# Eight weight slots in layer 1 of a two-layer decoder trunk, the feed-forward norm behind its first gate unit, and the scaled residual written ahead of its square

### What does this kernel compute?

```python
def rms_norm(x, g):
    xf = x.astype(jnp.float32)
    y = xf * lax.rsqrt(jnp.mean(xf * xf, axis=-1, keepdims=True) + RMS_EPS)
    return (y * g.astype(jnp.float32)).astype(x.dtype)

def odd_mixer_prompt(h, w_in, pool_w, pool_scale, w_out):
    ...
    yc = pool_mix(upad, uc, jnp.arange(L), pool_w, pool_scale)
    ...
    yd = dilated_prompt(q, k, v)
    out = jnp.concatenate([yc, yd.reshape(bn, L, -1)], axis=-1) @ w_out
    ...

def cross_attn(h, mk, mv, w_q, w_o):
    bn, L, _ = h.shape
    q = (h @ w_q).reshape(bn, L, CA_HEADS, CA_HEAD_DIM)
    o, _ = attend(q, mk, mv, jnp.ones((L, mk.shape[1]), dtype=bool))
    return o.reshape(bn, L, -1) @ w_o

def swiglu(h, w_in, w_out):
    g, u = jnp.split(h @ w_in, 2, axis=-1)
    return (jax.nn.silu(g) * u) @ w_out

def reference(...):
    xp, xs = x_prompt, x_sample
    ...
    for l in range(DEPTH):
        hp = rms_norm(xp, norm_mix[l])
        ...
        xp = xp + op
        xs = xs + os_
        mk, mv = memory_kv(mem_prompt, norm_mem[l], w_ca_kv[l])
        ...
        xp = xp + cross_attn(rms_norm(xp, norm_ca[l]), mk, mv, w_ca_q[l], w_ca_o[l])
        xs = xs + cross_attn(rms_norm(xs, norm_ca[l]), cache_mem_k[l], cache_mem_v[l], w_ca_q[l], w_ca_o[l])
        xp = xp + swiglu(rms_norm(xp, norm_ffn[l]), w_ffn_in[l], w_ffn_out[l])
        xs = xs + swiglu(rms_norm(xs, norm_ffn[l]), w_ffn_in[l], w_ffn_out[l])
    ...
```

### Which lines change?

The diff does three things. Layer 1 gets a ring of eight slots, `w_wide`, beside the old one: from the fourth unit behind the dilated attention on, units are loaded there. It lies where buffers of earlier stages lay, so SyncE starts it when that attention's sample output is written. TensorE waits for a semaphore of each slot. Second, the sum of squares and the root of `ffn1` move behind the first gate unit, whose eviction is put off until `rs_q` is there, and its SiLU is issued by ScalarE in the norm's step. Third, in layer 1 ScalarE writes the scaled residual `hq` ahead of the square, and a semaphore of its own (`q_scaled`) lets TensorE's first query unit and first gate unit start on a chunk once it is scaled. The hunk that lists the new order of placing the buffers in SBUF is left out here.

```diff
--- before.py
+++ after.py
@@ -67,7 +67,7 @@
 TAIL_FROM, MID_FROM = 704, 352
 DIL_KEYS = 3 * P
 UNIT = CH * P
-RAW, RING = 3, 3
+RAW, RING, WIDE = 3, 3, 8
 LOOK = 2
 GAINS = ("mix0", "mix1", "ca0", "ca1", "mem0", "mem1", "ffn0", "ffn1", "final")
 SMALL = 6
@@ -118,7 +118,7 @@
         self.total, self.last, self.ready, self.c, self.n, self.l, self.i, self.g = total, last, ready, c, n, l, i, g
         self.kv, self.into, self.silu, self.t, self.job, self.pt = kv, into, silu, t, job, pt
         self.jobs = jobs
-        self.beside, self.pieces = None, 0
+        self.beside, self.pieces, self.scaled = None, 0, 0
         self.draw, self.mixes, self.turns, self.what, self.need = draw, mixes, turns, what, need
         self.name, self.done, self.added, self.group, self.by_chunk, self.put_off, self.late = name, done, added, group, by_chunk, put_off, late
 
@@ -367,6 +367,7 @@
             s = sc.lin("h" if l == 0 else "hq", tiles, "ca_q", ("ca_q", l, 0, n), first if n == 0 else None, n=n, l=l,
                        put_off=l == 1 and n == 0)
             if l == 1 and n == 0:
+                s.scaled = 1
                 sc.norm("ca1", [(0, QUERIES)], splits[-1], s)
             return sc.tiles
         need = {}
@@ -395,8 +396,12 @@
             hid = []
             for i in range(HID // halves):
                 n = hf * (HID // halves) + i
-                sc.lin("h" if l == 0 else "hq", tiles, "gate", ("ffn_in", l, 0, n), first if n == 0 else None, i=i, l=l,
-                       silu=sc.silu)
+                late = l == 1 and n == 0
+                s = sc.lin("h" if l == 0 else "hq", tiles, "gate", ("ffn_in", l, 0, n), first if n == 0 else None, i=i, l=l,
+                           silu=sc.silu, put_off=late)
+                if late:
+                    s.scaled = CH + 1
+                    sc.norm("ffn1", [(0, QUERIES)], splits[-1], s)
                 sc.lin("h" if l == 0 else "hq", tiles, "up", ("ffn_in", l, 1, n), None, 1, i=i, l=l, silu=sc.silu)
                 sc.silu += len(tiles)
                 hid.append((sc.splits, 0))
@@ -550,11 +555,11 @@
              7: [part(uc_turn, 0), part(uc_turn, 1)], 8: [part(uc_turn, 2)], 9: [part(uc_turn, 3)]}
     out = sc.paired_attention(jobs, fills, "dil", 1, 7, early)
     sc.ring(narrow=False)
+    sc.wide_from, sc.wide_free = len(sc.units) + RAW, out.splits[0] + 1
     ready = pool_ready + [(out.splits[0] + 1, sc.mix)] + [(0, 0)] * (PAIRS - 1)
     splits = residual("odd_out", 1, "gq", ready, "ca1")
     ready = ca(1, splits)
     splits = residual("ca_o", 1, "gq", ready, "ffn1")
-    sc.norm("ffn1", [(0, QUERIES)], splits[-1])
     splits = ffn(1, splits, "final")
     sc.norm("final", [(0, QUERIES)], splits[-1])
     sc.add("final")
@@ -593,6 +598,7 @@
     out += [("q0", [P, PAIRS, 3 * P + 4], F32, "conv", "att0b"), ("q0_pair", [P, 2, 2 * (SLOTS - 3 * P - 4)], F32, "conv", "att0b"), ("mask_d", [P, 4, 2 * P], F32, "conv", "att0b"),
             ("mask_a", [2 * A_QUERIES, A_BLOCKS, A_KEYS], F32, "conv", "att0b"), ("kt_swa", [P, P + 1], F32, "conv", "att0b"),
             ("vt_swa", [P, P + 1], F32, "conv", "att0b")]
+    out += [("w_wide", [P, WIDE, UNIT], F32, "out1", "ffn1")]
     for when, first, last, keys, turned in (("att0", "att0a", "att0b", SLOTS, 512), ("cross0", "cross0", "cross0", MEM, MEM),
                                             ("att1", "att1", "cross1", SLOTS, 512)):
         out += [(f"p_{when}", [P, PROBS, keys], F32, first, last), (f"pt_{when}", [P, 2, turned], F32, first, last),
@@ -680,7 +687,7 @@
         turn_bank, mix_bank = bank(TURN_BANK), bank(MIX_BANK)
         names = ("unit_hi", "unit_lo", "tile_done", "freed", "sums_read", "hi_ready", "lo_ready", "rooted", "rs_ready", "scored", "peaked",
                  "biased", "exped", "normed", "turned", "turned_in", "mixed", "mix_hi", "mixed_out", "gated",
-                 "bumped", "queried", "kept", "convolved", "sample_set", "dve_chain", "consts_set", "x_summed", "answered",
+                 "bumped", "queried", "kept", "convolved", "sample_set", "dve_chain", "consts_set", "x_summed", "q_scaled", "answered",
                  "compacted")
         sem = {n: ctx.enter_context(nc.semaphore(n)) for n in names}
         gate = ctx.enter_context(nc.semaphore("past_waits"))
@@ -688,7 +695,15 @@
         x_landed = [ctx.enter_context(nc.semaphore(f"x_landed{n}")) for n in range(CH)]
         loads = {n: ctx.enter_context(nc.semaphore(f"loaded_{n}")) for n in LOADS}
         stored = {n: ctx.enter_context(nc.semaphore(f"stored_{n}")) for n in ("k0", "k1", "v0", "v1", "mk", "mv", "other")}
+        wide_landed = [ctx.enter_context(nc.semaphore(f"wide_landed{i}")) for i in range(WIDE)]
         block = ctx.enter_context(nc.Block())
+
+        def raw_place(n):
+
+            if n < sc.wide_from:
+                return buf["w_raw"][:, n % RAW, :], landed[n % RAW], 16 * (n // RAW + 1), n - RAW
+            i = n - sc.wide_from
+            return buf["w_wide"][:, i % WIDE, :], wide_landed[i % WIDE], 16 * (i // WIDE + 1), n - WIDE if i >= WIDE else None
 
         acts = {"h": {"s": (buf["h_hi"], buf["h_lo"]), "r": (buf["hr_hi"], buf["hr_lo"]), "z": (buf["hz_hi"], buf["hz_lo"])}, "g": {"s": (buf["g_hi"], buf["g_lo"])},
                 "hq": {"s": (buf["hq"], None)}, "gq": {"s": (buf["gq"], None)},
@@ -874,12 +889,15 @@
                         x_in(chunk)
                     for name in CONSTS:
                         sp.dma_start(buf[name][:], dram[name]).then_inc(loads["consts"], 16)
-                if n >= RAW and sc.split_no[n - RAW] is not None:
-                    sp.wait_ge(sem["unit_lo"], sc.split_no[n - RAW] + 1)
-                elif n >= RAW:
-                    sp.wait_ge(sem["tile_done"], sc.unit_done[n - RAW])
-                sp.dma_start(buf["w_raw"][:, n % RAW, 0:P * nk],
-                             dram["w"][offset:offset + P * P * nk].rearrange("(p c) -> p c", p=P)).then_inc(landed[n % RAW], 16)
+                place, done, _, before = raw_place(n)
+                if n == sc.wide_from:
+                    sp.wait_ge(sem["lo_ready"], sc.wide_free)
+                if before is not None and before >= 0 and sc.split_no[before] is not None:
+                    sp.wait_ge(sem["unit_lo"], sc.split_no[before] + 1)
+                elif before is not None and before >= 0:
+                    sp.wait_ge(sem["tile_done"], sc.unit_done[before])
+                sp.dma_start(place[:, 0:P * nk],
+                             dram["w"][offset:offset + P * P * nk].rearrange("(p c) -> p c", p=P)).then_inc(done, 16)
                 offset += P * P * nk
 
             sp.dma_start(dram["conv_past_out"], dram["conv_past_row"]).then_inc(stored["other"], 16)
@@ -938,17 +956,19 @@
                         tile_free(group)
                     whole = sc.split_no[s.unit] is None
                     if t == 0 and whole:
-                        pe.wait_ge(landed[s.unit % RAW], 16 * (s.unit // RAW + 1))
+                        pe.wait_ge(raw_place(s.unit)[1], raw_place(s.unit)[2])
                     elif t == 0:
 
                         pe.wait_ge(sem["unit_lo"], sc.split_no[s.unit] + 1)
                     out = bank(group.bank, P, b - a)
-                    slot = s.unit % RAW if whole else sc.split_no[s.unit] % RING
+                    slot = None if whole else sc.split_no[s.unit] % RING
                     for k in range(s.nk):
                         kk = s.k0 + k
                         if s.ready and t == 0:
 
-                            splits, mixes = s.ready[kk]
+                            if s.scaled:
+                                pe.wait_ge(sem["q_scaled"], s.scaled + kk)
+                            splits, mixes = (0, 0) if s.scaled else s.ready[kk]
                             if mixes:
                                 pe.wait_ge(sem["mixed_out"], mixes)
                             if splits:
@@ -956,7 +976,8 @@
                         c = slice(P * k, P * k + P)
                         terms = [("w_raw", hi)] if whole else [("w_hi", hi), ("w_hi", lo), ("w_lo", hi)]
                         for i, (w, x) in enumerate(terms):
-                            mm = pe.matmul(out, buf[w][:, slot, c], x[:, kk, a:b], start=(kk == 0 and i == 0),
+                            block_ = raw_place(s.unit)[0][:, c] if whole else buf[w][:, slot, c]
+                            mm = pe.matmul(out, block_, x[:, kk, a:b], start=(kk == 0 and i == 0),
                                            stop=(kk == s.total - 1 and i == len(terms) - 1))
                     mm.then_inc(sem["tile_done"], 1)
 
@@ -1181,8 +1202,12 @@
                 w = P * units[n][2]
                 copy(buf["w_hi"][:, i % RING, 0:w], buf["w_raw"][:, n % RAW, 0:w]).then_inc(sem["unit_hi"], 1)
 
-            def square_and_scale(s, square, source_, hi, name):
-
+            def square_and_scale(s, square, source_, hi, name, scaled_first=False):
+
+                if scaled_first:
```

(15 more changed lines are left out.)

### Where does the old version spend its time?

How to read it: one execution, slowest core, us unless ns; L and a number is a source line. 1 busy time by engine, 2 the same in 40 slices (tenths; PEclk the granted TensorE clock), 3 DMA queues, 4 the chain that set the end, 5 groups by cost and what they waited for, 6 DMA issues and landing times.

```text
span 1430.7 us, 23660 instructions; the slowest of 8 cores (1417.9 to 1430.7 us)
## 1 busy us (share of the span) xinstructions
PE 1359.5 (95%) x9662; PEld 1296.2 (91%) x9662; DVE 497.7 (35%) x1329; ACT 435.3 (30%) x900; POOL 375.9 (26%) x172
## 2 busy tenths in 40 slices
PE   5999988999999999999999999999999999999997
PEld 5899986999997999999999999999998787899996
DVE  6655455352245361222211222222444433321211
ACT  7333333354233354322211222223333221221100
POOL 1212211347310347433333333334222000000000
PEclk9999998999999999999999999999999989899999
DMA  7311203226511227322222222222443045366774
GB/s 211 114 45 45 60 30 99 89 77 204 177 45 30 89 78 219 122 85 75 70 76 91 89 75 88 65 67 79 154 153 116 16 127 169 99 198 204 208 207 151
DMA packets 45448, 157.32 MB, mean 110 GB/s; under 512 B 5688, under 2 KB 9152, under 8 KB 43933
## 3 DMA queue, kind: packets, MB, share of 16 engines
q1 hardware_dynamic: 39100, 134.62, 30.9%
q10 hardware_dynamic: 6241, 21.20, 4.4%
HBM read 147.78 MB, written 8.05 MB: 109 GB/s over the span
## 4 chain that ended last, share of the span: by engine, by line
PE 76%; DVE 5%; DMA 2%; ACT 2%; issue 2%; POOL 1%; DVEq 0%; ACTq 0%
PE psum L959 67%; DMA w_raw<-in_w 2%; PE psum L1077 1%; PE psum L1033 1%; PE psum L1055 1%; PE psum L1016 1%; PE psum L1092 1%; PE psum L1044 1%; POOL w_lo L905 1%; PE psum L1143 1%; DVE p_att L1634 1%; PE psum L1128 0%; PE psum L1153 0%; DVE m_lo L1397 0%; DVE g_lo L1733 0%
## 5 line engine op out<-in xcount | busy, mean ns | idle before, releaser
L905 POOL TENSOR_TENSOR w_lo<-w_raw,w_hi 128x1024 fp32r<-128x1024 f32 (+1 forms) x162 | 375.0, 2318 | 736.5 <-ACT w_hi L1165 736.4
L959 PE MATMUL psum<-h_hi,w_hi 128*128 128x298 f32 (+3 forms) x1248 | 381.6, 306 | 2.7 <-DVE rs L1746 1.9
L959 PE MATMUL psum<-h_hi,w_lo 128*128 128x298 f32 (+3 forms) x1248 | 378.4, 303 | 0.0
L959 PE MATMUL psum<-h_lo,w_hi 128*128 128x298 f32 (+3 forms) x1248 | 378.0, 303 | 0.0
L959 PEld LDWEIGHTS psum<-h_hi,w_hi 128*128 128x128 f32 x1248 | 236.7, 190 | 4.4 <-DVE rs L1746 2.2
L959 PEld LDWEIGHTS psum<-h_hi,w_lo 128*128 128x128 f32 x1248 | 237.1, 190 | 0.6
L959 PEld LDWEIGHTS psum<-h_lo,w_hi 128*128 128x128 f32 x1248 | 236.9, 190 | 0.7
L1165 ACT ACTIVATE w_hi<-w_raw 128x1024 fp32r<-128x1024 f32 (+1 forms) x162 | 161.3, 998 | 158.3 <-PE psum L959 125.8
L959 PE MATMUL psum<-hq,w_raw 128*128 128x178 f32 x896 | 141.5, 317 | 4.9 <-DMA w_raw<-in_w 4.8
L959 PEld LDWEIGHTS psum<-hq,w_raw 128*128 128x128 f32 x896 | 137.3, 191 | 8.4 <-issue 4.1
L959 PE MATMUL psum<-hid_lo,w_hi 128*128 128x298 f32 x352 | 105.7, 300 | 0.0
(11 more groups left out here) (255 smaller groups left out, 1982.9 us busy)
## 6 DMA issues: line engine op xcount, KB each, us to landing
w_raw<-in_w SPq DMA_DIRECT2D x234, 512.0 KB, 3.9
xin<-in_x SPq DMA_DIRECT2D x8, 582.0 KB, 12.7
w_raw<-in_w SPq DMA_DIRECT2D x16, 192.0 KB, 2.4
w_raw<-in_w SPq DMA_DIRECT2D x8, 384.0 KB, 4.0
x<-in_x ACTq DMA_DIRECT2D x1, 2384.0 KB, 13.9
mem<-in_mem ACTq DMA_DIRECT2D x2, 1024.0 KB, 5.6
out_mk<-mk ACTq DMA_DIRECT2D x2, 1024.0 KB, 6.5
out_mv<-mv ACTq DMA_DIRECT2D x2, 1024.0 KB, 4.6
```

The source lines that it names most:

```text
L905: pool.tensor_tensor(buf["w_lo"][:, i % RING, 0:w], buf["w_raw"][:, n % RAW, 0:w], buf["w_hi"][:, i % RING, 0:w].bitcast(F32), ALU.subtrac ...
L959: mm = pe.matmul(out, buf[w][:, slot, c], x[:, kk, a:b], start=(kk == 0 and i == 0), stop=(kk == s.total - 1 and i == len(terms) - 1))
```

### How long did it take before?

| what | us |
|---|---|
| median of 3 runs | 1432.75 |
| lowest, highest | 1432.51, 1544.56 |
| the profiled execution's own time | 1432.49 |
| its span on the slowest core (core 1) | 1430.7 |
| spans of the eight cores | 1417.9 to 1430.7 |
| TensorE busy | 1359.5 (95%) |
| VectorE, ScalarE, GpSimd busy | 497.7, 435.3, 375.9 |

### What happened to the run time?

Faster: a run takes 0.75% less time than it did.

| | before | after |
|---|---|---|
| median of 20 runs each, us | 1443.08 | 1421.62 |
| lowest, us | 1429.96 | 1418.67 |
| ratio of the times | | 0.9925, 95% interval 0.9899 to 0.9950 |
| span of the slowest core in the profile, us | 1430.7 (core 1) | 1417.6 (core 3) |
| spans of the eight cores, us | 1417.9 to 1430.7 | 1414.3 to 1417.6 |

The kernel became 0.75% faster, about 10.7 us of 1432.75. Some executions on either side were disturbed, which lifts the median of before; the ratio leaves them out.

The account below looks back on a forecast made before the run. From the end of the layer-1 attention to the final norm TensorE was taken to set the time; 5.3 (weight waits) + 1 (clock) + 1.7 (norm) = 8 us on the slowest core, giving 1424.5 us, between 1417 and 1431.

Parts of the forecast that it names:

- Eight slots remove TensorE's waits for weights: End of layer-1 attention to final norm: wide ring removes five waits for weights, nearly all of 5.3 us gained.
- the clock behind the late load: Unit after the 9.68 us load took 4.33 us at clock 0.83; without the wait, 1 of 1.8 us gained.
- The late load in the cross attention: One load took 9.68 us against about 5 us of lead; 1 of the following unit's 1.8 us over counted.
- The norm behind the first gate unit: Feed-forward norm: removes the sum matmul's wait for ssum_q, 1.7 us gained; chunks 0 to 6 cover the last scaled chunk.
- The scale ahead of the square: Serves the norm's place at the first gate unit; worth nothing by itself elsewhere.
- The burst of eight loads sharing bandwidth: Ring start: 4.2 MB lands after 20 us, first wanted after about 8; costs 12 against 8 gained, 1437 us.

### Why the prediction named the right cause and sized it too small

**The main cause.** The kernel became 0.75% faster (ratio 0.9925, 0.9899 to 0.9950) because eight slots end the pauses in which TensorE stood before a weight unit that hadn't landed. With three slots a load was wanted 4.65 us after its issue in the median, where no load was late, and took 3.3 to 5.7 us; with eight it is wanted 16.75 us after. With the ring alone, the norm and the square put back, the kernel was 0.79% faster (0.9921, 0.9892 to 0.9951), and on the mean of eight cores the 44 gate and up units went from 109.90 to 106.48 us, the 24 `ffn_out` units from 56.34 to 53.42, the cross attention from 49.87 to 48.19: 8.0 us. Loading an eighth of each unit into the old three slots gave the same 106.48, 53.41 and 48.20 us, so it is the landing that cost the time and nothing else about the slots. With four slots and the rest of the change the gate and up units and `ffn_out` took what they take with eight (106.78 and 53.42 us), so four were enough there.

**Eight slots remove TensorE's waits for weights: right in kind, mis-sized.** This is the step that failed: the price of the waits. The prediction took 5.3 us, the idle time of the matmul rows before loads on the slowest core, and 1 us for the clock behind the late load, 6.3 us in all. That core lost 10.7 us by the stages, against the mean of the ring alone: 51.91 against 48.19 us in the cross attention, 111.43 against 106.48 in gate and up, 55.42 against 53.42 in `ffn_out`. The prediction also took a late load for a rare case, with about 5 us from issue to use. On that core 17 of the 68 units from the first gate unit on began late by 20 ns or more, and only four of these pauses stand among the waits of the matmul rows, with 3.4 of the 5.3 us. The loads behind those four, from the chain that ended last (core 1 of the kernel before; start, us from issue to landing):

```profile
1281.14 5.74 DMA w_raw<-in_w
...
1309.06 5.62 DMA w_raw<-in_w
...
1346.81 5.68 DMA w_raw<-in_w
...
1362.57 5.22 DMA w_raw<-in_w
```

The matmul rows show only the part of a pause that is longer than the overlap: records of 312 ns start about 151 ns apart, so each pause must first use up some 160 ns in which TensorE still counts as busy, and the first record or two behind a pause last up to 418 ns, which counts as busy too. The records of TensorE's weight loads last 189 ns at the same distance, so only some 40 ns can hide there, and their idle time shows nearly all of the loss. For the kernel before, core 1, from 1250 us on (busy us, mean ns, then idle us before):

```profile
L959 PE MATMUL psum<-hq,w_raw 128*128 128x178 f32 x704 | 108.6, 315 | 3.0 <-DMA w_raw<-in_w 2.9
L959 PEld LDWEIGHTS psum<-hq,w_raw 128*128 128x128 f32 x704 | 106.5, 189 | 5.0 <-DVE gate L1539 2.5 <-DVE val L1527 1.2 <-issue 0.8
L959 PE MATMUL psum<-hid,w_raw 128*128 128x178 f32 x352 | 55.0, 316 | 0.5 <-DMA w_raw<-in_w 0.5
L959 PEld LDWEIGHTS psum<-hid,w_raw 128*128 128x128 f32 x352 | 53.2, 189 | 2.1 <-DMA w_raw<-in_w 1.5 <-issue 0.2
```

and for the kernel after, core 3, from 1247 us on:

```profile
L980 PE MATMUL psum<-hq,w_wide 128*128 128x178 f32 x704 | 106.8, 313 | 0.0
L980 PEld LDWEIGHTS psum<-hq,w_wide 128*128 128x128 f32 x704 | 106.6, 189 | 0.0
L980 PE MATMUL psum<-hid,w_wide 128*128 128x178 f32 x352 | 53.4, 314 | 0.0
L980 PEld LDWEIGHTS psum<-hid,w_wide 128*128 128x128 f32 x352 | 53.3, 189 | 0.0
```

The matmuls' idle time is 3.5 us, the weight loads' 7.1 us, and the two stages lost 4.95 + 2.00 = 6.95 us. The busy time tells where the rest was: the weight loads are busy as long in either kernel, but the matmuls 1.8 + 1.6 = 3.4 us longer before, and with their 3.5 us of idle time that makes the 6.9 us. About half of the 3.4 us, 1.7, is the added length of the 22 records behind pauses. The releasers beside the weight loads ("gate", "val", "issue") are misleading: those engines' work was the same in the kernel with three slots and an eighth of each load, where this idle time is gone too. The Trainium skill, "Perfetto Trace Analysis", section "Identifying the Most-Contended Engine", says that the busy share of matmuls is not a good measure of how close TensorE is to its peak, and names the busy share of LDWEIGHTS (the weight loads) among what to use instead; this trace agrees, with 7.1 us of idle weight loads against 6.95 us lost, where the matmul rows showed 3.5.

**The late load in the cross attention: there, and dearer than counted.** One load took 9.68 us while 2 MB of cross-attention memory came in on ScalarE's queue. On that core TensorE waited 1.9 us for weights, and the next unit took 4.33 us in place of 2.5 at a granted clock of 0.83 over ten microseconds, that is partly at 1.2 GHz. The prediction counted 1 us of those 1.8; with eight slots that stretch is at 1.00, and the core's stage stands 3.7 us above that of the ring alone, so the clock gives back all 1.8.

Cores 1 and 2 had paid this (51.91 and 52.59 us, both at 0.83 from 1190 to 1200 us). Core 4 (51.85 us) waited 1.7 us for weights at a clock of 1.00, and its last 10 us of the stage ran at 0.60, where core 0 had 0.82; why the clock fell further there is not shown. The other five lost little (47.82 to 49.17 us). The load itself is as late with eight slots: beside the same memory loads two units took 9.67 and 8.49 us to land (core 3), and TensorE didn't wait for either.

In the Trainium skill, "DMA: Bandwidth & Descriptors", section "Issuing engines are not separate DMA queues", loads from different engines run on the same 16 DMA engines and interleave; the trace agrees, with 9.68 us in the kernel before against a median of 4.3 us in the feed-forward stretch, where no other load runs.

**The norm behind the first gate unit, 1.7 us: nearly right.** It was to remove TensorE's wait for the sum of squares there, and that wait is gone. On top of the ring it gives 183.90 - 181.79 = 2.1 us from the first `ca_o` unit to the last `ffn_out` unit. On three slots the same move gave 1.2 us by single traces, too little against the scatter of the cores to say whether loads took part of it back.

**The scale ahead of the square, nothing by itself: right.** It was to serve the first gate unit; with it undone, ring and norm kept, the same three stages took 181.81 us against 181.79, so it wasn't needed there either.

**The burst of eight loads sharing bandwidth, the way to 1437 us: it didn't happen.** From 1160 to 1170 us 322 GB/s came in at a DMA share of 1.01, and no wait for a weight load stood in the trace (core 3). The eight loads were issued from 1153.3 to 1158.9 us and landed one after another, the first 5.3 us after its issue and the eighth 11.7 us, at 1170.6 us, not together at the end. The loads kept ahead; in the feed-forward stretch the ring moved 215 GB/s, which is what TensorE takes.

**The sum.** Eight microseconds were forecast, about 10.7 measured, with an interval (7.2 to 14.5 us) that holds both, and the stages that the change touches account for 10.2 on the mean core: 8.0 from the ring, 2.1 from the norm, and 0.1 more in the cross attention. The slowest core gained more (spans 1430.7 to 1417.6 us), as core 1 had lost 10.7 us to loads against 8.0 on the mean core. The eight-core mean of the spans fell by 7.8 us only (1423.9 to 1416.1), because in these two executions TensorE reached the first `odd_out` unit 2.45 us later after than before (1151.36 against 1148.91). With three slots and an eighth of each load, where that part is as before, it was 1150.21 us; whether the change has a share in the 2.45 us is not shown.

### What carries over to other kernels?

Where TensorE streams matmuls back to back, size a wait by the idle time of its weight loads, or by the distance from unit to unit against an undisturbed unit, not by the idle time of the matmul rows: here the matmul rows showed half. Choose the depth of a ring by the slowest landing, not the median: with n slots a load has a little less than n - 1 unit times. Three slots left 4.65 us in the median against a worst landing of 5.7 us and cost 6.3 us over 68 units; four left 6.46 us at least against 6.1 us and cost nothing. Beyond that depth more slots gave nothing in the stages measured; four did what eight did.

### What did the runs show of the hardware that was not expected?

A core of this kernel moved 322 GB/s over ten microseconds with its DMA engines at a share of 1.01, with weights alone, while seven other cores ran the same program; with three slots no stretch of that length on core 1, begun at any whole microsecond, that held weights alone showed more than 233 GB/s, though 342 GB/s came in from 1187 to 1197 us beside the memory loads. The landing of a 512 KB load grew with the loads in flight, not with the slots: in the feed-forward stretch about two were in flight on the mean and three at most with three, four and eight slots alike, and the median was 4.3, 4.7 and 4.7 us; of the eight issued within 5.6 us at the start of the ring, the first took 5.3 us and the eighth 11.7. And a pause of TensorE too short to show in the matmul rows still costs its full length: in the feed-forward stretch half of 7 us lost stood in no wait of a matmul.
